# TensorE's eight-matmul projections beside attention, each queued as two halves of four

**Profiler page.** The page is one execution under the profiler, slowest core; times in us unless marked ns, Lnnn a source line. Parts: engine busy times, 40 slices in busy tenths (PEclk is TensorE's granted clock), DMA queues, the critical chain, the costliest instruction groups (busy, mean ns, idle before and its releaser), DMA issues.

```text
span 2157.0 us, 50593 instructions; the slowest of 8 cores (2139.4 to 2157.0 us)
## 1 busy us (share of the span) xinstructions
PE 1942.9 (90%) x18327; PEld 1138.3 (53%) x18534; DVE 752.2 (35%) x1582; ACT 1327.9 (62%) x1896; POOL 361.2 (17%) x416
## 2 busy tenths in 40 slices
PE   4777987899999989899988998997988989999998
PEld 2444664466666656555655555554555434444443
DVE  5656655655555645001131215123100721011111
ACT  3444763477777767798899888885898221212131
POOL 8212210111011110001100111010000312222221
PEclk9999998999999999999999999997799989999999
DMA  6776874577757685834443445256321552020201
GB/s 146 209 214 171 204 198 137 141 197 187 185 142 175 164 184 140 220 115 125 125 140 111 126 123 163 84 124 169 95 85 43 153 199 79 20 79 20 78 1 59
DMA packets 150633, 287.42 MB, mean 133 GB/s; under 512 B 45084, under 2 KB 93111, under 8 KB 147192
## 3 DMA queue, kind: packets, MB, share of 16 engines
q1 hardware_dynamic: 140386, 253.70, 40.9%
q0 software_dynamic: 8800, 29.84, 8.7%
q10 hardware_dynamic: 1206, 0.63, 0.2%
HBM read 239.83 MB, written 82.51 MB: 149 GB/s over the span
## 4 chain that ended last, share of the span: by engine, by line
PE 66%; ACT 16%; issue 6%; DMA 5%; DVE 5%; SPq 1%; ACTq 0%; POOL 0%; DVEq 0%; another core or an unknown queue 0%; POOLq 0%
PE yb L1065 19%; ACT PT L1474 14%; PE sp L1198 14%; PE oa L1221 7%; PE sp L1065 6%; PE sp L1267 5%; PE oa L1065 3%; PE oa L1267 3%; PE yb L1267 2%; PE yb L1244 2%; DMA KTf<-kfst_k 1%; DMA KT<-KR 1%; DMA X<-x1t 1%; PE yb L1087 1%; DMA KTm<-kust 1%
## 5 line engine op out<-in xcount | busy, mean ns | idle before, releaser
L1474 ACT ACTIVATE PT<-sp 128x1024 bf16<-128x1024 f32 x960 | 934.8, 1022 | 181.9 <-PE sp L1198 164.8
L1198 PE MATMUL sp<-QQ,KT 96*128 96x512 bf16 (+12 forms) x3328 | 645.5, 303 | 79.5 <-ACT PT L1474 45.3
L1221 PEld LDWEIGHTS oa<-VV,PT 128*128 128x128 bf16 x7680 | 362.1, 98 | 194.0 <-issue 21.1
L1221 PE MATMUL oa<-VV,PT 128*128 128x65 bf16 x7680 | 398.1, 195 | 7.7 <-DVE rd L1677 7.0
L1198 PEld LDWEIGHTS sp<-QQ,KT 96*128 96x128 bf16 (+1 forms) x3328 | 226.6, 98 | 190.8 <-issue 128.7
L1065 PE MATMUL yb<-h2T,wG 128*128 128x512 bf16 x573 | 141.1, 382 | 4.8 <-DMA h2T<-HOS 3.1
L1880 POOL TENSOR_TENSOR mgT<-mtmp 128x512 bf16<-128x512 f32 x32 | 40.5, 1266 | 497.0 <-DVE mtmp L1698 497.0
L1845 POOL COPY hTo<-hT 128x256 bf16<-128x256 bf16 x64 | 58.8, 939 | 356.8 <-DVE hT L1340 325.6
L1486 ACT ACTIVATE rl<-sp 128x512 bf16<-128x512 f32 x80 | 47.6, 597 | 106.4 <-PE sp L1065 100.8
L1065 PE MATMUL yb<-wfv,hT 128*128 128x512 bf16 x406 | 103.1, 397 | 10.6 <-DVE qmst L1340 3.7
L1677 DVE RECIPROCAL rd<-oa 128x4 f32<-128x4 f32 x64 | 11.5, 179 | 287.2 <-PE oa L1221 287.1
(11 more groups left out here) (346 smaller groups left out, 2476.1 us busy)
## 6 DMA issues: line engine op xcount, KB each, us to landing
xt<-xb SPq DMA_DIRECT2D x64, 512.0 KB, 6.4
VV<-Vm SPq DMA_DIRECT2D x40, 520.0 KB, 5.2
VV<-Vf SPq DMA_DIRECT2D x40, 520.0 KB, 4.4
KT<-KTm SPq DMA_DIRECT2D x80, 256.0 KB
KT<-KTf SPq DMA_DIRECT2D x80, 256.0 KB
KT<-KR SPq DMA_DIRECT2D x80, 128.0 KB
Vf<-vst SPq DMA_DIRECT2D x16, 520.0 KB, 5.1
Vm<-vmst SPq DMA_DIRECT2D x16, 520.0 KB, 6.7
```

What stands on the lines that cost most here:

```text
L1198: i = e.matmul(SP[sp][:, off:off + N], lhsT=KT[0:dk, n % NKV, (kb % 16) * 128:(kb % 16 + 1) * 128], rhs=QQ[0:dk, u % NQ, c0:c0 + N], start ...
L1221: i = e.matmul(OA[a][:, s * 65:(s + 1) * 65], lhsT=p128, rhs=VV[:, n // 2 % NVV, vo:vo + 65], start=new, stop=(last and blocks == 1))
L1474: i = e.activation(out=dst, in_=src, func=AF.Exp, scale=float(96 ** -0.5) if pr < 4 else 0.125)
```

**Starting point.**

| what | value |
|---|---|
| time, median of 3 runs (lowest to highest) | 2162.47 us (2159.68 to 2162.7) |
| the profiled execution: its own time | 2158.55 us |
| its span, on the slowest core | 2157.0 us |
| the cores' spans | 2139.4 to 2157.0 us |
| TensorE matmul busy | 1942.9 us, 90% of the span |
| ScalarE busy | 1327.9 us, 62% |
| VectorE busy | 752.2 us, 35% |
| chain that ended last | PE 66%, ACT 16%, issue 6%, DMA 5%, DVE 5% |

**Task.**

```python
h = rms_norm(x, ln_pre_mix)
z = einsum('bsd,de->bse', h, w_in) + b_in
(c_q, c_kv, k_r, fq, fk, fv, f_logit, ga_logit, gb_logit) = split(z, split_idx)
# mixer A: latent attention, 8 heads, keys 64 + 32 rotary
o_mla = causal_block_attention(q_mla, k_mla, v_mla, 96 ** -0.5)
y_mla = merge_heads(o_mla) @ w_o_mla
# mixer B: forgetting attention, 8 heads of 64, bias log_f_cum
o_fox = causal_block_attention(q_fox, k_fox, v_fox, 64 ** -0.5, log_f_cum)
y_fox = merge_heads(o_fox) @ w_o_fox
merged = sigmoid(ga_logit) * y_mla + sigmoid(gb_logit) * y_fox
x = x + rms_norm(merged @ w_out, ln_post_mix)
u = rms_norm(x, ln_pre_mlp) @ w_ff1
x = x + rms_norm(square(relu(u)) @ w_ff2, ln_post_mlp)
```

**Modification.** Six kinds of task (`kproj`, `vproj`, `qfox`, `gate`, `W`, `FF1`) are written into the y stream as two tasks of half the cost: a "half" of the first four matmuls and then the task itself with the last four, which alone signals. `FF1` is planned in the x stream, so it stays whole; so do the tasks planned ahead of the first mark. Both halves write the same bank; the waits ahead of the first four also stand ahead of the last four.

```diff
+HALVED = ("kproj", "vproj", "qfox", "gate", "W", "FF1")
...
         ybank[task] = (b, last_user.get(b))
         last_user[b] = task
+        if task[0] in HALVED and stream == "y" and not early[0]:
+            P.pe(cost / 2, "half", *task, stream=stream)
+            cost /= 2
         P.pe(cost, *task, stream=stream)
...
             def mm8(out, lhsT, rhs, task):
-                for fc in range(8):
+                for fc in part:
                     i = e.matmul(out, lhsT=lhsT(fc), rhs=rhs(fc), start=(fc == 0), stop=(fc == 7))
-                i.then_inc(*signal(*task))
-
+                if 7 in part:
+                    i.then_inc(*signal(*task))
+
+            halves = {task for task in order["pe"] if task[0] == "half"}
             for task in order["pe"]:
                 pe.begin(task)
+                part = range(4, 8) if ("half",) + task in halves else range(8)
+                if task[0] == "half":
+                    task, part = task[1:], range(4)
                 name, ix = task[0], task[1:]
```

More of the change, by code:

```diff
@@ L729, in __init__ @@
                 name, ix = task[0], task[1:]
+                if name == "half":
+                    continue
                 sem, by = SEM_OF.get(name, name), STEPS.get(name, 1)
```

**Outcome.** Faster: a run takes 1.7% less time than it did.

The changed kernel takes 2129.17 us in the median of 5 runs, against 2162.7 us for the kernel before in the same call: a ratio of 0.9834, with a 95% interval of 0.9804 to 0.9865. It is faster by about 33 us.

A forecast was written before the change was run, and what follows sets the result against it. TensorE was taken as the nearer bound from about 400 to 1500 us; 13 us fewer waits for exponentials plus 2 us of other idle time made 15 us won, giving 2148 us, with 2124 to 2166 us eight times in ten.

The forecast's parts named there:

- TensorE is the nearer bound, ScalarE's idle time costs nothing by itself, and only TensorE's own idle time can be won: From about 400 to 1500 us: ScalarE's 152.5 us waiting for scores costs nothing while TensorE is busy; no matmul is removed.
- The 76 us of idle time: TensorE's idle time from about 400 to 1500 us: 14.7 + 23.7 + 18.5 + 19.0 us over four stretches.
- Halves leave projection work for stretches that had none: In attention, scores go between halves of about 0.95 us, attention lags its plan less, and projections remain for ScalarE-paced stretches.
- About a third of the 38.1 us of waiting, some 13 us, and 2 us more: TensorE's 165 waits for exponentials, mostly without projections at hand, shrink by 13 us, remaining idle time by 2: 15 us.
- The last eighth of attention, which has no projections beside it, stays as it is: At attention's end, where no projections run beside it, no time was expected to change; likewise in the MLP.
- Against it: banks held longer, chains lengthened, a new order that waits as often as it saves: Projections' two banks and load chains make TensorE wait; 10 us added gives about 2172 us; slower by over 0.2%: chance 0.18.

**Why the prediction was right on the side and short on the size.**

The main cause of the measured gain: between the steps of attention (one group's scores and the value products that follow) TensorE waits for ScalarE's exponentials, and a piece of projection, whole or half, spares only about the next two steps that wait. Cut in halves and dealt in that size, the same matmuls make 528 pieces instead of 406 on one core; the waiting at the third and later steps behind a piece falls there from 130.6 to 84.4 us, against 10.4 us more for the projections. With exponentials of half the columns the kernels with and without the change take 2097.3 and 2091.6 us: with most of the waiting, the gain is gone, but for some 6 of 39 us on cores whose clock stayed high. That it is about two steps fits the two pairs of banks that the scores have; no run had another number of pairs, so this part is argued and not shown.

- *TensorE is the nearer bound, ScalarE's idle time costs nothing by itself, and only TensorE's own idle time can be won.* Right in kind. The 76 us of idle time that it counted is too much, since the trace of that core lacks some matmuls; a core with all of them shows 66 us in the same stretches. ScalarE's waits for scores between 300 and 1600 us fell by only 6.1 us (152.5 to 146.4, on the slowest core of each) while 33 us were won.
- *Halves leave projection work for stretches that had none.* Right in kind: behind the last projection 89 exponentials are left instead of 121, and that stretch shrank from 127 to 92 us.
- *About a third of the 38.1 us of waiting, some 13 us, and 2 us more.* This is the step that failed. The third was near, its base was not: counted from matmul start to matmul start, the waiting ahead of scores was 150 us on one core, for which the waits list shows 62 us (43.5 of it of the kind that the 38.1 us, of another core, are, 9.3 of it for loads), and 45 of the 150 went (30%). The waits list begins a wait only where the drawn end of the matmul ahead lies, 195 ns after its start, though the next could start after 30 ns; of each 0.23 to 0.32 us it shows 0.15 us or nothing. The Trainium skill, Perfetto Trace Analysis, section "Tensor Engine Instruction (MATMUL, LD_WEIGHTS)", says that a matmul's end in the profile is estimated and not observed. The trace agrees, in that the drawn end does not tell when the next matmul can start: steps 0.91 to 1.00 us apart, of 0.68 us of work, have 0.15 us of idle time drawn in every second one.
- *The last eighth of attention, which has no projections beside it, stays as it is.* Wrong, and the sum left out what came from there. The order is set by what is ready, not by the plan's eighths: score steps got ahead, and projections ran on beside the first 32 of what had been that stretch. Behind the last projection the third and later steps wait 27.6 us instead of 38.6 on one core, so 11 of the 46 us of waiting that went were won there, and 35 ahead of it.
- *Against it: banks held longer, chains lengthened, a new order that waits as often as it saves.* Not for the whole change: the last key or value task ends at 841 instead of 817 us on one core, and no new wait of that size shows. What did come against it stood in no term: two of the eight cores spent 41 and 48 us more at the lower clock level, and attention took some 10 us longer on them. The risk was real in kind, though. With halves in the old order, the scores alone let through between them, the kernel took 0.9% longer, and with whole tasks in the new order 1.5% longer. In these runs neither the cut, in that form, nor the order won alone; the kernel was faster where the order had been dealt for the pieces that ran.
- Of the two parts, gates and output projection halved alone gave 0.9875 of the time before and keys, values and queries alone 0.9978, not to be told from none. The second won something too, as the spans show, and most of it went to a lower clock on most cores: where cores kept a mean granted clock of 0.968 or more, the two took 23 and 15 us less than the kernel before, and the whole change 39 us less.

The Trainium skill, Perfetto Trace Analysis, section "Optimization Strategy", says that where the most-contended engine changes over time, interleaving the regimes may help. The trace agrees, and adds the size of the pieces: one core's projections interleaved in 528 pieces instead of 406 saved it 36 us of attention.

**What to carry to other kernels.**

Where one engine's independent work fills its waits for another, count how many waits one piece can cover: here, with two buffers between the engines, it was about two, for pieces of eight matmuls and of four alike, so smaller pieces covered more, as long as the order was made for them. Measure TensorE's waits from start to start of matmuls at a step without waiting and at one with it; the idle time that the profile showed here was under half of it. A stretch that looks out of reach of a change can be within it when the order is dealt by readiness.

**What was not expected of the hardware.**

In the changed kernel's profiled execution two of the eight cores (3 and 4) ran at the lower clock level for 48 and 41 us from about 932 us on, where the others, with the same work, did not; near 910 to 920 us all eight had been there for 7 to 10 us. Core 1 (busy us of each engine, then the granted clock, DMA share, GB/s):

```profile
890.00:930.00 40.00, 31.46 (x331) 19.29 (x329) 3.78 (x11) 26.63 (x34) 4.85 (x10) 0.91 0.85 196
...
940.00:980.00 40.00, 36.42 (x449) 23.00 (x450) 1.22 (x4) 38.57 (x48) 0.00 (x0) 1.00 0.41 114
```

and core 3:

```profile
900.00:930.00 30.00, 20.43 (x189) 11.92 (x186) 1.22 (x4) 13.97 (x21) 3.67 (x7) 0.89 1.01 217
...
935.00:980.00 45.00, 44.81 (x369) 27.71 (x367) 0.61 (x2) 34.21 (x37) 0.00 (x0) 0.50 0.23 64
```

On both TensorE had first been busy for about two thirds to four fifths of the time (20.4 of 30 us, 31.5 of 40 us), while the DMA queues were nearly full. Behind that core 1 worked at 2.4 GHz, with 449 matmuls in 40 us, and core 3 at 1.2 GHz, with 369 in 45 us, though busy throughout (44.8 of 45 us). Attention took some 10 us longer on the two cores with this drop (1438.2 and 1436.4 us) than on the other six (1426.3 to 1430.0 us). Such a stretch of 41 to 51 us, begun between 920 and 970 us, stands in the profiled executions on seven cores with keys, values and queries alone halved, on three with whole tasks in the new order, and on three of the changed kernel with short exponentials; on no core of the kernel before, with either exponentials, with halves in the old order, or with gates and output projection alone halved. So it goes with the order that is dealt for halved keys, values and queries, and it looks like a price of the change, as far as one profiled execution of each kernel can show. What decides which core it hits was not tried.
